# A hybrid decoder layer on one core: the high and low parts of some weight chunks are made at other places in the instruction order

**Profiler page.** How to read it: one execution, slowest core, us unless ns; L and a number is a source line. 1 busy time by engine, 2 the same in 40 slices (tenths; PEclk the granted TensorE clock), 3 DMA queues, 4 the chain that set the end, 5 groups by cost and what they waited for, 6 DMA issues and landing times.

```text
span 952.9 us, 14553 instructions
## 1 busy us (share of the span) xinstructions
PE 873.4 (92%) x5981; PEld 788.8 (83%) x5981; DVE 599.7 (63%) x826; ACT 385.8 (40%) x401; POOL 90.9 (10%) x81
## 2 busy tenths in 40 slices
PE   6999999999999999999999997598899999999920
PEld 6989889888898998999999995477688888888710
DVE  3633473544756283133233546799999999999958
ACT  4423131141322333321321104476477777777600
POOL 3000000000000000101101011202011111110052
PEclk9988999999999999999999998699899999999965
DMA  9761053360534333222221912589899999999462
GB/s 282 249 243 46 14 192 116 100 221 22 171 129 124 131 97 94 89 89 89 89 89 48 396 71 73 208 312 353 308 375 419 418 415 410 417 419 389 185 232 94
DMA packets 79679, 195.78 MB, mean 205 GB/s; under 512 B 3905, under 2 KB 56857, under 8 KB 67336
## 3 DMA queue, kind: packets, MB, share of 16 engines
q1 hardware_dynamic: 72456, 169.40, 49.2%
q0 software_dynamic: 7168, 25.58, 7.1%
HBM read 167.65 MB, written 27.31 MB: 205 GB/s over the span
## 4 chain that ended last, share of the span: by engine, by line
PE 83%; DVE 11%; DMA 3%; issue 1%; ACT 1%; SPq 0%; POOL 0%; DVEq 0%
PE psum L436 24%; PE psum L438 23%; PE psum L437 23%; DVE split_lo L1400 3%; PE psum L1831 2%; PE psum L1850 2%; PE psum L1841 1%; DVE onehot L1495 1%; DVE last_lo L1400 1%; PE psum L2076 1%; DMA xg<-x_rows,idx_i 1%; PE psum L1879 1%; DMA xn<-in_x_prompt_dram 1%; PE psum L2030 1%; PE psum L1865 1%
## 5 line engine op out<-in xcount | busy, mean ns | idle before, releaser
L436 PE MATMUL psum<-x_hi,split_lo 128*128 128x272 f32 x704 | 210.2, 299 | 1.2 <-DVE pbl L1363 1.2
L438 PE MATMUL psum<-x_hi,split_hi 128*128 128x272 f32 x704 | 203.2, 289 | 0.0
L437 PE MATMUL psum<-x_lo,split_hi 128*128 128x272 f32 x704 | 203.0, 288 | 0.0
L1400 DVE TENSOR_TENSOR split_lo<-raw,split_hi 128x2048 fp32r<-128x2048 f32 x72 | 163.4, 2288 | 10.7 <-ACT split_hi L955 9.1
L955 ACT CAST split_hi<-raw 128x2048 fp32r<-128x2048 f32 x72 | 137.7, 1914 | 52.3 <-PE psum L438 47.3
L431 DVE TENSOR_TENSOR split_lo<-raw,split_hi 128x2048 fp32r<-128x2048 f32 x35 | 80.0, 2290 | 116.8 <-ACT split_hi L412 116.7
L436 PEld LDWEIGHTS psum<-x_hi,split_lo 128*128 128x128 f32 x704 | 133.7, 190 | 5.4 <-issue 2.7
L437 PEld LDWEIGHTS psum<-x_lo,split_hi 128*128 128x128 f32 x704 | 133.8, 190 | 1.5 <-issue 1.0
L438 PEld LDWEIGHTS psum<-x_hi,split_hi 128*128 128x128 f32 x704 | 133.5, 190 | 0.0
L436 PE MATMUL psum<-split_hi,xgl 128*128 128x512 f32 x188 | 74.8, 398 | 0.2 <-DVE xgl L1556 0.2
L438 PE MATMUL psum<-split_hi,xgh 128*128 128x512 f32 x188 | 73.4, 391 | 0.0
(11 more groups left out here) (373 smaller groups left out, 1760.6 us busy)
## 6 DMA issues: line engine op xcount, KB each, us to landing
raw<-in_w_e_gate_dram SPq DMA_DIRECT2D x32, 1024.0 KB, 8.3
raw<-in_w_e_up_dram SPq DMA_DIRECT2D x32, 1024.0 KB, 7.9
raw<-in_w_e_down_dram SPq DMA_DIRECT2D x32, 1024.0 KB, 7.5
raw<-in_w_in_dram SPq DMA_DIRECT2D x26, 1024.0 KB, 6.0
cb<-in_state_C_dram SPq DMA_DIRECT2D x8, 1024.0 KB, 8.2
out_dram<-cb SPq DMA_DIRECT2D x8, 1024.0 KB, 6.1
y_slots<-ys POOLq DMA_DIRECT2D x15, 512.0 KB, 8.2
y_slots<-x_hi POOLq DMA_DIRECT2D x2, 2048.0 KB, 10.6
```

The lines of the kernel that those rows point to most:

```text
L436: nc.tensor.matmul(out, a_lo, b_hi, start=first, stop=False)
L437: nc.tensor.matmul(out, a_hi, b_lo, start=False, stop=False)
L438: return nc.tensor.matmul(out, a_hi, b_hi, start=False, stop=last)
L1400: v.tensor_tensor(lo, raw2[:, n % MOE_SLOTS, :], hi.bitcast(F32), ALU.subtract).then_inc(w_lo, 1)
```

**Timings so far.**

| what | value |
|---|---|
| median time | 954.28 us |
| profiled execution: its own time, its span | 954.28 us, 952.9 us |
| TensorE busy | 873.4 us (92%) |
| VectorE busy, ScalarE busy | 599.7 us (63%), 385.8 us (40%) |
| shares of the chain that ended last | PE 83%, DVE 11%, DMA 3% |
| granted TensorE clock, 132 to 552 us | 1.00 in every stage |
| cast of one chunk, ScalarE, L412 | 35 times, mean 1906 ns |
| subtraction of one chunk, VectorE, L431 | 35 times, mean 2290 ns |
| evacuation of one S unit, ScalarE, L821 and L823 | 192.50 to 193.37 us |
| sigmoid of M1, ScalarE, L903 | 360.15 us, 0.62 us long |
| making of one pbl, VectorE, L1363 | 784 ns |

**Reference program.**

```python
z = x @ w_in                       # columns q, k, v, o, i, f, u, gate_A, gate_B; x is 512 + 32 rows of 1024
h, c1, n1, m1 = _mlstm(q, k, v, li, lf, c0, n0, m0)      # 4 heads of 256
h = (h - mu) * lax.rsqrt(var + LN_EPS) * hn_gain
y_a = (sigmoid(o) * h) @ w_proj_a
pooled = causal_pool(u, buf)       # 4 groups of 128 channels, windows 2, 4, 8, 16, minus the token
y_b = (einsum('btgc,gce->btge', pooled, w_pool) * pool_scale) @ w_proj_b
mix = sigmoid(ga) * y_a + sigmoid(gb) * y_b
x = layer_norm(ALPHA * x + mix @ w_out)
x = layer_norm(ALPHA * x + moe(x))  # 16 experts in 4 groups, top 1 group, then top 2 experts in it
```

**Modification.** No operation is added or taken away. Four places in the order of ScalarE's and VectorE's programs move:

- At each head's end ScalarE first copies the sample values three times, makes the high part of chunk 3h + 8, and only then evacuates S0 and S1. VectorE makes the low part of that chunk right after it, ahead of the next head's decay, instead of after its sample queries.
- The high part of chunk C_GA0 + 1 is made before S0 and S1 of the last head are evacuated, its low part before the pooling rows are copied out.
- The high part of chunk C_PB + 1 is made before the first two pooled units are read, and its low part before the first pbl, instead of between the second and the third.

```diff
--- before.py
+++ after.py
@@ -772,9 +772,7 @@
             j = Z["W", h]
             ac.wait_ge(z_done, j + 1)
             nc.scalar.copy(ve[0:NS, PT, 0:DH], wide(j)[0:NS, 0, 0:DH]).then_inc(z_free[j % 2], 1)
-
-        def repeat_values(h):
-            z_evacuated(ac, Z["W", h])
+            z_evacuated(ac, j)
             for g in range(1, 4):
                 last = nc.scalar.copy(ve[g * NS:(g + 1) * NS, PT, 0:DH], ve[0:NS, PT, 0:DH])
             last.then_inc(sv_ok, 1)
@@ -795,7 +793,6 @@
         key(0, 1)
         dense_split_hi(ac, 4)
         sample_values(0)
-        repeat_values(0)
         for h in range(H):
             j = Z["B", h]
             ac.wait_ge(z_done, j + 1)
@@ -842,6 +839,8 @@
             nc.scalar.copy(gh[:, ct, :], o_gate[ct][:]).then_inc(gh_ok, 1)
 
         for h in range(H - 1):
+            if h:
+                heads_out(h - 1)
             decay(h)
             ac.wait_ge(t_done, T_HEAD + T_PER_HEAD * h + 7)
             ac.wait_ge(qm_ok, h + 1)
@@ -853,11 +852,10 @@
             key(h + 1, 1)
             dense_split_hi(ac, 3 * h + 7)
             sample_values(h + 1)
-            heads_out(h)
-            repeat_values(h + 1)
             dense_split_hi(ac, 3 * h + 8)
 
         h = H - 1
+        heads_out(h - 1)
         decay(h)
         gate_sig(0)
         ac.wait_ge(t_done, T_HEAD + T_PER_HEAD * h + 7)
@@ -887,10 +885,9 @@
             v = ext[:, g, BUF + SEQ:EXT].rearrange("p (b t) -> p b t", b=DB)[:, :, BUF:BUF + DT]
             nc.scalar.copy(v, wide(j)[:, 1, SEQ - HALF:HALF].rearrange("p (b t) -> p b t", b=DB)
                            ).then_inc(z_free[j % 2], 1)
-            if g == 1:
-                dense_split_hi(ac, C_GA0)
+            if g % 2:
+                dense_split_hi(ac, C_GA0 + g // 2)
         heads_out(H - 1)
-        dense_split_hi(ac, C_GA0 + 1)
         gate_sig(6)
         gate_sig(7)
         gate_high(6)
@@ -911,7 +908,7 @@
         ac.wait_ge(gl_ok, KT)
         mix_sig(0, 0)
         mix_sig(0, 1)
-
+        dense_split_hi(ac, C_PB + 1)
         def pooled_high(g):
             j = Z["P", g]
             ac.wait_ge(z_done, j + 1)
@@ -919,7 +916,6 @@
 
         pooled_high(0)
         pooled_high(1)
-        dense_split_hi(ac, C_PB + 1)
         ac.wait_ge(pool_out, 32)
         mix_sig(0, 2)
         pooled_high(2)
@@ -1261,8 +1257,6 @@
             keys(h, 0)
             keys(h, 1)
             sample_queries(h)
-            if h:
-                dense_split_lo(ve_, 3 * h + 5)
             sample_keys(h)
             scores(h, 0)
             if last_head:
@@ -1304,6 +1298,8 @@
                 gate_low(4)
                 gate_low(5)
                 dense_split_lo(ve_, C_O3)
+            else:
+                dense_split_lo(ve_, 3 * h + 8)
 
         ve_.wait_ge(gl_ok, 6)
         v.memset(ext[:, :, 0:BUF], 0.0)
@@ -1314,6 +1310,7 @@
         for g in range(NG):
             last = v.tensor_copy(seqs(ext, g)[:, :, 0:BUF], hist[:, g])
         last.then_inc(t_free[T_POOL % 2], 1)
+        dense_split_lo(ve_, C_GA0 + 1)
         t_evacuated(ve_, T_POOL)
         z_evacuated(ve_, Z["U", 2])
         z_evacuated(ve_, Z["U", 3])
@@ -1341,7 +1338,6 @@
         gate_mult(7)
         gate_low(6)
         gate_low(7)
-        dense_split_lo(ve_, C_GA0 + 1)
         dense_split_lo(ve_, C_PB)
 
         first16 = const("first16").rearrange("p (g t) -> p g t", g=NG)
@@ -1355,10 +1351,9 @@
             step(v.tensor_tensor(pt[:, g, 0:16], sums[:, BUF:BUF + 16], first16[:, g], ALU.mult))
             v.tensor_tensor(pt[:, g, 0:16], pt[:, g, 0:16], ext[:, g, BUF:BUF + 16], ALU.subtract
                             ).then_inc(pt_ok, 1)
+        dense_split_lo(ve_, C_PB + 1)
         for g in range(NG):
             j = Z["P", g]
-            if g == 2:
-                dense_split_lo(ve_, C_PB + 1)
             ve_.wait_ge(pbh_ok, g + 1)
             v.scalar_tensor_tensor(two(pbl[:, g, :]), halves(j), pscale[:, g:g + 1], two(pbh[:, g, :]).bitcast(F32),
                                    ALU.mult, ALU.subtract).then_inc(z_free[j % 2], 1)
```

**Outcome.** Slower: a run takes 1.6% more time than it did.

After the change the kernel takes 968.76 us (median of 4 runs, 968.04 to 969.16) where the kernel before takes 954.05 us: 14.7 us more, a ratio of 1.0158 with an interval of 1.0141 to 1.0176. It is slower, as forecast, and inside the range; the forecast was 966.3 us. The profiled execution took 969.72 us and has a span of 968.3 us, 15.4 us more than before.

The account below looks back on a forecast made before the run. TensorE was taken to bound the kernel where the change acts; stalls of 7.3 us at heads' ends, 1.6 after U3 and 3.2 before M2 sum to 12.1 us, going through to the end: 966.3 us, range 961.5 to 970.

Parts of the forecast that it names:

- earlier splits could bring nothing: Where TensorE bounds the kernel, no product waits for a chunk, so earlier chunk splits buy nothing.
- The heads' ends: At three heads' ends copies and cast precede S0's evacuation; TensorE loses about 2.4 us each, 7.3 us in all.
- The pooling's start: After U3 the cast delays S0 until 336.0 us, where TensorE went on at 334.38 us: 1.6 us lost.
- M2: In the pooling, sigmoid, cast, subtraction and pbl in one row start M2 at about 365.8 instead of 362.65: 3.2 us.
- VectorE's own delay would not count: VectorE's later decay and pooling copies still end before TensorE wants them, a projection unit of about 6 us between.
- The step that failed: TensorE's granted clock was read as 1.00 from 132 to 552 us; the 12.1 us sum has no clock term.
- The counter-case: Evacuations needed later than read, casts relieve ScalarE and VectorE, stalls vanish: about 953 us; chance of within 0.3% 0.05.

Follow-up runs that it names:

- the last two experiments: Kernel before with only the three sample-value copies ahead of the evacuation of S0 and S1, 954.11 us; kernel before with only the pooling-start move, 954.57 us; unchanged 953.28 us.

**Why the prediction was right, and which term it missed.**

**The main cause.** ScalarE now makes a weight chunk's high part ahead of the evacuation of a PSUM buffer that TensorE needs next, and TensorE, the engine that bounds this part, stands still meanwhile. Its waits for the evacuated S units (a head's transposed rows) went from none to 8.3 us in four, the wait ahead of M2 (the unit that takes the first pooled unit's buffer) from 0.6 to 3.6 us. With the order at the heads' ends put back on both engines the kernel took 961.15 us instead of about 968 (the kernel before took 953.07 there, times the full change's 1.0158), and the 8.3 us fell to 1.4.

**That earlier splits could bring nothing** held: in the kernel before no dense product waited for a chunk, so the moved splits removed no wait. From the last pooled units' products to the end of the dense products it took 182.1 us before and after.

**The heads' ends, forecast as 2.4 us each, 7.3 us in all** (three times 2.4 is 7.2), measured 2.5 us each where the clock stayed up. The sum of the operations ahead of the evacuation, read from the rows of the kernel before, was right: copies 1.24, cast 1.9, evacuation about 0.9 us. It put the next unit's first product 2.4 us later, and it came 2.3 us later; the forecast left out that this product takes 0.39 us in the chain behind a wait instead of 0.13. The two small misses cancel in part. The Trainium skill says in "Perfetto Trace Analysis", section "Optimizing Tensor Performance", that matmul groups should rotate through PSUM banks so that one group's evacuation overlaps the next group's products. The trace agrees and shows where that ends: with two buffers in turn, the transposes of the two S units and of the keys (1.22 and 0.87 us) cover 2.1 us behind the end of the unit before them, and an evacuation that is ready only 4.4 us behind it is not covered.

**The pooling's start, 1.6 us forecast,** was 1.6 us, in the full change and with that move alone (82.25 us for the stretch instead of 80.66).

**M2, 3.2 us forecast,** was 3.0 us (5.50 us from the end of the unit before it to its first product, instead of 2.54): sigmoid, cast, subtraction and pbl (the low part of a pooled unit) stood in one row as forecast, and overlapped by a little more. With the subtraction alone put back M2 started 1.6 us sooner.

**That VectorE's own delay would not count** held: with only VectorE's order at the heads' ends put back the kernel took 968.01 us, and TensorE waited the same 8.3 us.

**The step that failed** is one that the forecast took without a word: that TensorE would go on at full clock behind each stall. It named the granted clock of 1.00 and then counted waits alone. In the profiled execution the five stalls cost 12.2 us, against 12.1 forecast, and the low clock another 3.0: it fell to 0.50 behind the first head's end and behind M2, about 1.5 us each time. Together that is 15.3 us, and 14.7 us were measured over the whole kernel. That the fall at M2 belongs to the stall there is shown: with the order at the pooled units put back the clock stayed at 1.00, and the stretch took 28.47 us, as before (28.52), instead of 32.99. The Trainium skill tells in "TensorE: Matmul & The Clock Gate", section "A second HAM failure mode: psum-queue depth-cycling", of a kernel whose small idle times between groups sent the clock back and forth between half and full speed. The granted clock here also goes from 1.00 to 0.50 and back, but behind single waits of 2.3 and 3.6 us, and not behind each of them.

**The counter-case** (later evacuations do not matter, about 953 us) did not come about: even with the 1.24 us of copies alone ahead of the evacuation TensorE waited 0.5 us at each head's end, and lost 0.8.

**What to carry to other kernels.**

On an engine that both prepares operands and empties PSUM, what matters is who waits: where no product waits for a chunk, a 1.9 us cast ahead of an evacuation is paid by TensorE, less the work it still has in hand (here under 1 us), and plus a slower first product (here 0.26 us); the same cast right behind the evacuation cost TensorE nothing here. Count the slack in TensorE's own row, from the end of the last unit to the first product that needs the buffer, and price what is put ahead against it. When a change adds stalls of more than 2 us to a stretch at full clock, widen the forecast upwards, since the granted clock may fall behind them.

**What the runs showed of the hardware.**

- The fall of the clock does not follow from the length of the stall alone. Behind the 2.3 us wait at the first head's end the granted clock fell to 0.50 in all four kernels that have it (and there in none of the four without it), at the second in none of the four, at the third in two of the four. Behind the 3.6 us wait ahead of M2 it fell in three of three kernels, for a price of 1.5 to 2.6 us. It fell in none behind a wait of 2.0 us there (one kernel), 1.4 us at the pooling's start (six kernels) or 0.5 us (three waits in one kernel). What sets the three heads' ends apart stays open; these are single profiled executions.
- The first product behind a wait takes 0.39 to 0.40 us in the chain and 0.13 us without a wait, at the same granted clock of 1.00. A wait of 0.5 us so costs 0.8.
- The spread of one kernel's runs goes with the granted clock over the whole run. With the order at the pooled units put back, the runs at 0.955 to 0.959 took 960.0 to 962.2 us, those at 0.951 took 966.4 and 967.5; with only VectorE's order at the heads' ends put back it was 965.4 and 966.3 at 0.955, 969.7 and 971.7 at 0.949 and 0.947.
- The clock's low stretch at the start moves whole times by as much as a stall. The kernel before was below 1.00 in all windows from 66 to 78 us of its profile, the one with the copies ahead from 66 to 72 us. From the broadcast rows at 67 us to the first head's scores at 82 us this stretch took 14.28 us before and 12.80 us after the change, which does not touch it, and 11.2 to 12.9 us in the other six kernels.
- The kernel before ranged from 950.09 to 958.47 us over 19 runs on the chip of the last two experiments, wider than the 2.3 us or 1.6 us that the two smallest experiments move; for them the waits in the trace decide, not the times.
